# Weights times values and the output copy, one step later in the stick-breaking attention

### What does this kernel compute?

```python
def sb_attend(q, q_pos, k, v, k_pos):
    z = jnp.einsum('bqhd,bkhd->bhqk', q, k) * (SB_HEAD_DIM ** -0.5)
    mask = (k_pos[None, :] < q_pos[:, None])[None, None]
    log_keep = jnp.where(mask, jax.nn.log_sigmoid(-z), 0.0)
    suffix = lax.cumsum(log_keep, axis=3, reverse=True) - log_keep
    a = jnp.where(mask, jnp.exp(jax.nn.log_sigmoid(z) + suffix), 0.0)
    return jnp.einsum('bhqk,bkhd->bqhd', a, v)
```

### What was edited?

In step n + 4 of the loop, `values_of` is n. The halves of the product ran where `values_of` is even, so in steps of short rows; they now run where it is odd, in steps of long rows, each one step later, and still behind the first transposing task. The copy of the output, which ScalarE did at the end of the step with `values_of % 4 == 2`, is now at the end of the step with `values_of % 4 == 3`. Nothing is computed that was not computed before.

```diff
@@ scalar: step
-                if values_of is not None and values_of % 4 == 2:
+                if values_of is not None and values_of % 4 == 3:
                     output(i, values_of // 4)
@@ tensor: step
                     if j < len(S.tasks(n)) and not (last and n >= S.STEPS):
                         turn(i, n, j)
-                    if j == 0 and values_of is not None and values_of % 2 == 0:
+                    if j == 0 and values_of is not None and values_of % 2 == 1:
                         values(i, values_of // 4, values_of % 4 // 2)
```

### Where does the old version spend its time?

One profiled execution on the slowest core, in us unless ns is written; L12 is line 12 of the kernel. 1 busy time (PEld: TensorE's weight loads), 2 busy tenths in 40 slices (PEclk: granted clock), 3 DMA queues, 4 the chain that ended last, 5 costly groups with the idle time before them and its releaser, 6 DMA issues. The chain is left out here.

```text
span 2958.3 us, 41830 instructions
## 1 busy us (share of the span) xinstructions
PE 2844.5 (96%) x16003; PEld 2512.5 (85%) x16003; DVE 1155.6 (39%) x1778; ACT 945.6 (32%) x1926; POOL 623.6 (21%) x482
## 2 busy tenths in 40 slices
PE   7979998899999999999899999998999999999998
PEld 6868896688998899889798877776899899989997
DVE  5656663343332233233411008886443233323333
ACT  4335444221221122112222219996131122112212
POOL 3100002021211121112111116664031122112211
PEclk9989998899999999999899999999999999999999
DMA  4211113401110111011234447655021111111102
GB/s 140 85 55 45 43 50 96 157 22 43 58 50 21 43 57 47 24 43 43 73 125 148 150 119 180 169 140 169 1 65 36 36 43 57 32 39 43 57 29 78
DMA packets 190588, 214.97 MB, mean 73 GB/s; under 512 B 17281, under 2 KB 151937, under 8 KB 190465
## 3 DMA queue, kind: packets, MB, share of 16 engines
q1 hardware_dynamic: 190464, 213.30, 24.0%
HBM read 165.65 MB, written 47.61 MB: 72 GB/s over the span
## 5 line engine op out<-in xcount | busy, mean ns | idle before, releaser
L1530 DVE TENSOR_TENSOR x<-m_ps,x 128x512 f32<-128x512 f32 x324 | 223.8, 691 | 607.1 <-PE m_ps L76 606.5
L1575 DVE TENSOR_TENSOR m_sq<-m_relu 128x384 f32<-128x384 f32 x192 | 170.7, 889 | 505.0 <-ACT m_relu L1462 505.0
L74 PE MATMUL m_ps<-h_h,m_up0h 128*128 128x384 f32 x768 | 257.0, 335 | 0.0
L76 PE MATMUL m_ps<-h_h,m_up0l 128*128 128x384 f32 x768 | 256.7, 334 | 0.0
L75 PE MATMUL m_ps<-h_l,m_up0h 128*128 128x384 f32 x768 | 256.7, 334 | 0.0
L1462 ACT ACTIVATE m_relu<-m_ps 128x384 f32<-128x384 f32 x192 | 94.5, 492 | 506.9 <-PE m_ps L76 506.9
L74 PE MATMUL m_ps<-h_h,m_up1h 128*128 128x384 f32 x768 | 256.5, 334 | 0.0
L75 PE MATMUL m_ps<-h_l,m_up1h 128*128 128x384 f32 x768 | 256.5, 334 | 0.0
L76 PE MATMUL m_ps<-h_h,m_up1l 128*128 128x384 f32 x768 | 256.5, 334 | 0.0
L1457 ACT CAST m_dn0h<-m_dn_raw 128x1024 fp32r<-128x1024 f32 x16 | 16.8, 1051 | 547.1 <-PE m_ps L76 547.0
L1510 POOL TENSOR_TENSOR m_dn0l<-m_dn_raw,m_dn0h 128x1024 fp32r<-128x1024 f32 x16 | 38.2, 2390 | 528.2 <-ACT m_dn0h L1457 528.2
(11 more groups left out here) (569 smaller groups left out, 7190.1 us busy)
## 6 DMA issues: line engine op xcount, KB each, us to landing
m_up_raw<-in_mlp_w_up SPq DMA_DIRECT2D x64, 512.0 KB, 4.7
m_dn_raw<-in_mlp_w_down SPq DMA_DIRECT2D x64, 512.0 KB, 3.4
h_raw<-scratch_oT SPq DMA_DIRECT2D x4, 1536.0 KB, 15.0
scratch_qr<-a_qrst SPq DMA_DIRECT2D x9, 512.0 KB, 3.4
a_x<-in_x_prompt SPq DMA_DIRECT2D x8, 512.0 KB, 4.9
b_qr<-scratch_qr SPq DMA_DIRECT2D x4, 1024.0 KB, 6.7
scratch_oT<-b_o SPq DMA_DIRECT2D x32, 128.0 KB, 1.7
new_p_sb_k<-d_rows SPq DMA_DIRECT2D x16, 256.0 KB, 2.1
```

The lines of the kernel that those rows point to most:

```text
L74: pe.matmul(out, w[0], m[0], start=start, stop=False)
L76: return pe.matmul(out, w[1], m[0], start=False, stop=stop)
L1530: dve.tensor_tensor(x[:, t, cols], bank[:, 4 + n % 3, :], x[:, t, cols], ALU.add).then_inc(added.sem, 1)
L1575: dve.tensor_tensor(sq[n % 2][:], relu[n % 2][:], relu[n % 2][:], ALU.mult).then_inc(sq_done.sem, 1)
```

### What were the times without the change?

| what | before |
|---|---|
| median of 3 runs | 2964.41 us |
| profiled execution, own time | 2960.41 us |
| profiled execution, span | 2958.3 us |
| mean granted TensorE clock | 0.983 |
| PE busy in the span | 2844.5 us (96%) |
| DVE busy | 1155.6 us (39%) |
| ACT busy | 945.6 us (32%) |
| POOL busy | 623.6 us (21%) |

### What was expected?

The prediction took TensorE to bound the attention stage, with ScalarE close behind. 8.1 us of waits removed and 3 us returning gave 5 us gained, 2964.4 - 5 = 2959.4 us; it predicted 2959.5 us, 2950 to 2970 in 8 of 10 cases.

### Did it help?

New time over old: 1.0021, so close to no change.

The change made the kernel slower. It takes 2968.9 us, the median of 12 runs (2966.54 to 2971.97), against 2962.65 us before (12 runs, 2960.48 to 2965.26): a ratio of 1.0021, 95% interval 1.0012 to 1.0030, so 6.3 us more. The profiled execution has a span of 2967.9 us; a part of its distance to the 2958.3 us of before lies ahead of the changed stage, which begins 3.8 us later. The stage itself can be timed in the trace, from its first weight load for scores to the start of VectorE's last copy, that of the sampled outputs. Before it runs from 1771.7 to 2035.3 us, 263.6 us; after from 1775.5 to 2044.9 us, 269.4 us. That is 5.8 us more, nearly all of the 6.3 us.

A forecast was written before the change was run, and what follows sets the result against it.

The forecast's parts named there:

- TensorE sets the pace, ScalarE is close behind: Attention stage: TensorE is busy for 258.54 of 262.00 us and ScalarE for 239.43, so TensorE is the slower.
- The change can only take away or add waits of TensorE: Attention stage: matmuls, sigmoids and copies stay as they are, so only TensorE's waits can change; no size of its own.
- 8.1 us of waiting for ScalarE's copies go away: Product with the values: waits for copies of transposed weights, 5.3 us before weight loads and 2.8 before matmuls, nearly vanish.
- 3 us come back as other waits: Attention stage: ScalarE waits more for later second chunks of scores, partly free; 3 us estimated to return as other waits.
- The late second chunk of scores makes ScalarE the bound (the way to the slower side, 2973 us): Long steps: ScalarE idles 0.5 us in each of 64, about 9 us slower; slower by over 0.2% had 0.23.
- The short step takes about 1.4 us and the long one about 2.6 us after the change, instead of 2.70 and 1.33 us: TensorE's step times in the group shown: moving the product, 1.30 us of the short step, shifts the balance to the long.

### Why was the prediction wrong?

The prediction was 2959.5 us (2950 to 2970), faster by 5 us, with 0.42 for faster by over 0.2% and 0.23 for slower by over 0.2%. The kernel became slower by 6.3 us (2968.9 against 2962.65 us, ratio 1.0021, interval 1.0012 to 1.0030). That this lies inside the range is owed to the width of the range, not to the mechanism.

The main cause is the order of TensorE's own work. The product with the values has 64 weight columns, and most other work has 128. In the short steps it stood next to a small task of the sampled streams, and half of those are narrow too (32 weight columns), so that both shared one stretch of narrow work. In the long steps the product is a narrow stretch by itself. Timed from short step to short step, the places where the sampled task is narrow became longer by a median of 0.19 us, 4.9 us in 31 places; where it is full-width the median is 0.04 us, 1.1 us in 32 places. Together that is 6.0 us. The stage as a whole, from its first weight load to its last copy, became 5.8 us longer.

**TensorE sets the pace, ScalarE is close behind.** Right. With one more full-width matmul in each of 64 long steps the kernel took 12.0 us longer, 0.19 us each. Moving ScalarE's waits from one chunk of scores to the other did not shorten the time.

**The change can only take away or add waits of TensorE.** This is the step that failed. The matmuls are the same, but their order is not, and what one costs depends on its neighbour. With one extra matmul of 64 weight columns between full-width work in 64 places the kernel took 2984.4 us, with one of 128 columns 2973.54 us: the narrower one costs 0.17 us more. A transposing task of four blocks takes 0.36 us until the next work starts when scores follow it and 0.54 us when the product does; 14 such tasks had the product behind them before, and 57 after. Over the stage TensorE spends 5.6 us more at transposing tasks and 1.8 us more at scores, and 1.5 us less at the small tasks of the sampled streams. The weight loads show it as gaps for which the profile names no releaser: 212 before, 43.8 us, and 242 after, 48.5 us, without one long wait at the start of the stage. The Trainium skill, "TensorEngine Tiling (Array Packing)", section "Tiling Modes", says that changing the tiling mode drains TensorE. That the gaps are such drains is not shown; the traces agree in that 30 more gaps, of 0.16 us each, came with 32 more narrow stretches.

**8.1 us of waiting for ScalarE's copies go away.** The term was mis-sized by about three times. The two rows, 5.3 us for the weight loads and 2.8 us for the matmuls, tell of the same events twice: in the timeline the load and the matmul that start at 1809.99 us wait for the same copy, 0.50 us by the one and 0.31 us by the other. The matmuls lost 2.8 us, in 9 places. That wait did vanish.

**3 us come back as other waits.** Missed. With 2.8 us gained and 5.9 us lost in total, an estimated 8.7 us came back, and hardly any of it as a wait that the profile names: the matmuls' waits for other engines, apart from the product's for those copies and one at the start of the stage, are 0.6 us before and 1.1 us after.

**The late second chunk of scores makes ScalarE the bound (the way to the slower side, 2973 us).** The direction came true and the wait came as described, 19.7 us in 31 places, but it is not what costs. With the product behind the second transposing task of the long step, ScalarE's wait for second chunks fell to 0.3 us and the kernel still took 2968.62 us; ScalarE then waited 23.4 us for first chunks instead. With the product ahead of the first transposing task ScalarE waited as long in all as in the changed kernel (23.8 against 23.7 us), mostly for transposed blocks, and 2.5 of the stage's 5.8 us came back.

**The short step takes about 1.4 us and the long one about 2.6 us after the change, instead of 2.70 and 1.33 us.** Nearly right, and the miss is the loss itself: the two steps that took 4.03 us take 1.47 and 2.75 us, 4.22 us together. The uneven split moved from the short step to the long one, and nothing in the runs shows a gain from it.

Open is what happens inside TensorE at such a border, and why its price depends on the work in front. With the product ahead of the first transposing task, behind scores, there are as many narrow stretches as in the changed kernel, and yet the places beside a narrow sampled task became longer by a median of only 0.14 us and the others shorter by 0.01 us. Two further kernels, in which only the halves beside a narrow sampled task or only the others were moved, took 2973.96 and 2975.2 us; both have a new wait of TensorE for the output copy (7.4 and 5.5 us), so that their times say nothing on the price of the order.

### What carries over to other kernels?

When the busiest engine is TensorE and a change only reorders its work, price the order: read start-to-start distances for each succession of work in the timeline before, and count how often each occurs after. In this kernel it was cheaper to keep matmuls with few weight columns together. When a weight load and its matmul each show a wait for the same instruction, look in the timeline whether it is one wait before adding the two.

### What did the runs show of the hardware?

A pair of matmul instructions with 64 weight columns between full-width ones cost 0.17 us more than a pair with 128 columns (2984.4 against 2973.54 us over 64 places), and four transposed blocks took 0.18 us longer until the product started than until scores did (0.54 against 0.36 us). A product with 64 weight columns moved away from a task with 32 cost a median of 0.19 us, moved away from a task with 128 a median of 0.04 us. TensorE was recorded busy for 200.00 of 200 us while it ran 2.5% fewer matmuls than before at the same granted clock of 1.00; only the distances between starts, and the weight loads' 143.54 against 145.09 us, showed it.
